# Hybrid decoder step: a new order of masks, row sums, roots and exponentials

## The chip, the cores and the metric

The kernel runs on one core of a Trainium2 chip. The metric is the device time of one execution in microseconds, the median of three runs. The core's engines work side by side and are tied by semaphores: TensorE (PE in the profile; PEld are its weight loads), VectorE (DVE), ScalarE (ACT), GpSimd (POOL) and SyncE (SP), which issues most of the DMAs.

## The reference

Two layers of a decoder trunk, for a prompt of 2048 tokens and a batch of 8 x 4 sampled tokens, in float32:

```
for each layer:
  h = RMSNorm(x);  p = h @ w_in                  # 1024 -> 3328 columns
  A: q, k = rotary(RMSNorm(q) g_q), rotary(RMSNorm(k) g_k)    # 8 query heads, 2 key heads of 64
     s = mask(q k^T) / 8                         # window of 128: two blocks of 128 keys
     m = max(max(s), sink);  p = exp(s - m);  o = p v / (sum(p) + exp(sink - m))
  B: retention in chunks of 128 with a state, 4 heads of 128, then RMSNorm of each head
  x = x + concat(silu(g_A) o, silu(g_B) ret) @ w_out
```

The outputs are x of both parts, the keys and values of the window, and the states of B. RMSNorm(x) is x / sqrt(mean(x^2) + 1e-6).

## The kernel before

A layer has four phases, each with its own block of weights: A (attention), B0 and B1 (two retention heads each), O (the output projection). In each the rows pass in 17 steps: the 16 tiles of 128 prompt rows, and one step for the 32 sampled rows. Products are made of float16 halves: a value is split into a high half (ScalarE) and a low half (VectorE), and three matmuls stand for one. While one phase runs, VectorE and ScalarE convert the next phase's weights in the same way (`w_low`, L924, and `w_high`, L1710): in A the block of B0, in steps 8 to 15, two pieces a step.

Each engine has its own program, a list written out by hand, and waits on semaphores; nothing is reordered when it runs. A step of phase A (`a_step` in each engine's program) works on three tiles at once. For tile s it projects queries, keys, values and gate. For tile t = s - 1 it splits queries and keys (`a_lo`, L1025 and L1027), multiplies them into scores (PE, L640), masks them and takes the row maximum (`a_softmax`, `a_mask`, L1096), and exponentiates (ScalarE, `a_exp`, L1780), with each row's sum as a by-product. For tile u = s - 2 it multiplies probabilities by values (PE, L680) and scales the result by one over the row sum and by the gate (`a_mix_head`, L1171). The 8 heads are worked on in two groups of 4; group 0 has its scores in S0 and S1 and its product in OB, group 1 in X0 and X1 and in TK.

Between exponentials and that product the probabilities are split (`a_phi`, L1796 and L1801, and `a_plo`, L1053 and L1058) and turned by a DMA transposition from SP's queue (`prob_T`, L2219). The split halves of group 0 lie on the same memory as the masked scores of its heads 0 and 1, so the masks of the next tile wait for the landing of the transposition (semaphore `a_tp[0]`, named a_probsT_landed0 in the lists below).

One over the row sum is a chain of three small VectorE instructions for each group (`a_rr_link`: L1121 adds the sink's term, L1124 takes the reciprocal, L1128 scales). The normalization of tile s needs one over a square root, of which VectorE makes a first guess on the float's bits and three Newton steps (`rsqrt`, `rsqrt_link`, `rsqrt1`). It is a chain too: each link waits for the one before, by a semaphore. In phase A the links are laid between the heads of `a_mix_head`, so that something is done while a link is on its way. In `b_mix` (phases B0 and B1), `p_rstd` (prologue) and `h_rstd` (normalization between the layers) the chain stands by itself. The guess takes three instructions:

```
ch(V.tensor_scalar(y.bitcast(I32), x.bitcast(I32), 1, None, ALU.logical_shift_right))
V.tensor_scalar(x, x, -0.5, None, ALU.mult)
ch(V.tensor_scalar(y.bitcast(I32), y.bitcast(I32), -1.0, MAGIC, ALU.mult, ALU.add))
```

At the end of a step VectorE multiplies the gate (`gate`, L1039) by the projection, for which ScalarE has taken the tanh (`a_tanh`, L1746); then come `a_plo` of group 0 (L1053) and the second piece of weights (L924). In layer 0, steps 4 to 12 end with a part of the prologue (`p_low`, L1364).

Of the kernel before, what the change touches and what calls it, by code (L numbers as in the profile page):

```python
# [175 lines left out]
class Chain:  # L176
# [3 lines left out]
    def __init__(self, eng, sem, links, times):  # L180
        self.eng, self.sem, self.links, self.base, self.n = eng, sem, links, times * links, 0
# [16 lines left out]
def trunk(nc, x_prompt, x_sample, cache_k, cache_v, state_ret, w_in, w_out, norm_g, q_g, k_g, sinks,  # L198
          rope_ap, rope_as, rope_bp, rope_bs, mask_a, mask_s, decay, decay_s, cols, ident,
          y_p, y_s, nk_p, nv_p, nst_p, nk_s, nv_s, nst_s, mixed):  # L200
    with ExitStack() as ctx:
# [662 lines left out]
        def _(v):  # L864
            V = nc.vector

            def rsqrt(ch, x, y, t):
# [9 lines left out]
            def rsqrt_link(ch, x, y, t, i):  # L877

                ch.wait()
                if i == 0:  # L880
                    ch.put(V.tensor_scalar(y.bitcast(I32), x.bitcast(I32), 1, None, ALU.logical_shift_right))
                    V.tensor_scalar(x, x, -0.5, None, ALU.mult)
                elif i == 1:
                    ch.put(V.tensor_scalar(y.bitcast(I32), y.bitcast(I32), -1.0, MAGIC, ALU.mult, ALU.add))
# [383 lines left out]
            def b_mix(ph, L, s):  # L1268
# [69 lines left out]
            def h_rstd(L, s):  # L1338
# [10 lines left out]
            def p_rstd(j):  # L1349
# [68 lines left out]
            def layer(L, last):  # L1418
# [24 lines left out]
                def a_step(s, k=None):  # L1443
# [25 lines left out]
                    ch = a_land_k(L, s)
                    if not u.sample:  # L1470
                        a_mix_open(L, u, 0, m0)
# [1005 lines left out]
```

## Time and profile before

| | |
|---|---|
| median of 3 runs | 1894.53 us (1891.21 to 1897.59) |
| profiled execution | 1895.16 us, of which the span from first to last instruction is 1893.3 us |
| busy in the span | PE 92%, PEld 50%, DVE 73%, ACT 44%, POOL 4% |
| chain that ended last, by engine | PE 49%, DVE 28%, DMA 7%, ACT 5%, issue 4% |
| granted clock of TensorE, mean | 0.982 of full speed |
| PE waits for VectorE's query half (L640 <- L1027) | 22.3 us, 13 times, longest 4.6 us |

Phase A of layer 0 lies at about 75 to 393 us of the span, B0 and B1 at 393 to 800, O at 800 to 1000; layer 1 follows with A at 1000 to 1305, B0 and B1 to 1715, and O. A row's duration overlaps the next where an engine is pipelined, so the distance between two starts says more than a duration, and busy shares are of one engine alone. "[0.99 <-PE TK L680]" behind a row is idle time of the engine in front of that instruction, and what ended it.

### The profile page before, as it was taken

Reading aid. Unit: us, or ns where it says so; the run is one execution under the profiler, and the core shown is the slowest. Engines: PE = TensorE matmul, PEld = TensorE weight load, DVE = VectorE, ACT = ScalarE, POOL = GpSimd, SP = SyncE. Lnnn points to the kernel's source line nnn. Section 1 sums busy time; section 2 is a strip of 40 time slices with the busy share of each in tenths; the row PEclk is TensorE's granted clock in tenths of the full one; section 3 lists DMA queues with packets and bytes.
Section 4 is the critical chain, followed back from the end, with each engine's and each line's share of the span. In section 5 each row is a group of like instructions: output and inputs, shape, how many; then the busy total and the mean of one; then the engine's idle time right before and its main releaser. Section 6 shows DMA issues by size and latency. Waiting matters only on the chain.

```text
span 1893.3 us, 35728 instructions
## 1 busy us (share of the span) xinstructions
PE 1750.9 (92%) x11512; PEld 947.6 (50%) x11512; DVE 1386.8 (73%) x4768; ACT 825.1 (44%) x1917; POOL 68.5 (4%) x108
## 2 busy tenths in 40 slices
PE   0787899999999999979998989999999999999999
PEld 0354555554555555533444555555555555555444
DVE  4768999988665766678875899998766677667442
ACT  2555567653443344332443556666344333442010
POOL 3010000001000000021001000000100000000000
PEclk9799999999999999998999999999999999999999
DMA  5864455466114311179893454544711133115774
GB/s 153 208 173 87 84 111 105 96 136 163 31 33 126 83 34 33 42 220 265 246 264 127 80 101 95 111 106 88 194 34 33 35 118 87 34 33 134 207 214 144
DMA packets 419519, 220.92 MB, mean 117 GB/s; under 512 B 360256, under 2 KB 391168, under 8 KB 419264
## 3 DMA queue, kind: packets, MB, share of 16 engines
q1 hardware_dynamic: 346336, 168.41, 36.8%
q0 software_dynamic: 9728, 35.66, 5.8%
q10 hardware_dynamic: 63360, 15.74, 5.0%
q8 instruction: 41, 0.67, 0.1%
q14 instruction: 54, 0.44, 0.1%
HBM read 88.75 MB, written 49.68 MB: 73 GB/s over the span
## 4 chain that ended last, share of the span: by engine, by line
PE 49%; DVE 28%; DMA 7%; ACT 5%; issue 4%; SPq 2%; DVEq 0%; ACTq 0%; POOL 0%
PE PB L550 21%; PE PA L550 21%; DMA r<-r 6%; DVE r L1096 2%; DVE r L1053 2%; DVE w_mx L907 2%; PE OB L724 1%; PE S L742 1%; PE S L704 1%; PE OB L732 1%; DVE mix L1171 1%; DVE r L1058 1%; ACT w_a L1780 1%; DVE w_a L924 1%; DVE w_b L924 1%
## 5 line engine op out<-in xcount | busy, mean ns | idle before, releaser
L550 PE MATMUL PB<-w_a,hT 128*128 128x512 f16 (+1 forms) x1920 | 402.9, 363 | 0.0
L550 PE MATMUL PA<-w_a,hT 128*128 128x512 f16 (+1 forms) x1920 | 401.9, 360 | 1.0 <-DVE land L1039 1.0
L550 PEld LDWEIGHTS PB<-w_a,hT 128*128 (+1 forms) x1920 | 186.2, 99 | 181.9 <-issue 15.0
L550 PEld LDWEIGHTS PA<-w_a,hT 128*128 (+1 forms) x1920 | 185.8, 99 | 177.3 <-issue 4.5
L550 PE MATMUL PA<-w_b,r 128*128 128x512 f16 x768 | 176.3, 387 | 12.3 <-DVE r L1335 7.2
L1863 ACT ACTIVATE w_a<-land 128x1024 uint16<-128x1024 uint16 x60 | 63.4, 1057 | 269.2 <-DVE land L1211 256.3
L550 PE MATMUL PB<-w_b,hT 128*128 128x512 f16 x768 | 175.9, 379 | 1.3 <-DVE r L1200 1.3
L550 PE MATMUL PB<-w_b,r 128*128 128x512 f16 x768 | 171.3, 379 | 1.7 <-DVE r L1329 0.9
L550 PE MATMUL PA<-w_b,hT 128*128 128x512 f16 x768 | 172.0, 379 | 0.0
L1780 ACT ACTIVATE r<-r,nm,unqk 128x256 f32<-128x256 f32 x192 | 112.6, 588 | 47.0 <-DVE sd L1109 47.0
L550 PEld LDWEIGHTS PA<-w_b,r 128*128 128x128 f16 x768 | 75.7, 100 | 108.2 <-DMA r<-r 13.0
L550 PEld LDWEIGHTS PB<-w_b,r 128*128 128x128 f16 x768 | 74.8, 98 | 92.4 <-DVE r L1335 1.5
L550 PEld LDWEIGHTS PB<-w_b,hT 128*128 (+1 forms) x768 | 74.7, 98 | 84.5 <-DVE r L1200 1.4
L550 PEld LDWEIGHTS PA<-w_b,hT 128*128 (+1 forms) x768 | 74.5, 98 | 84.6 <-issue 1.9
L1889 ACT ACTIVATE r<-r,minv 128x1024 f16<-128x1024 f32 (+1 forms) x34 | 39.0, 1148 | 147.8 <-DVE minv L1296 140.1
L1852 ACT ACTIVATE r<-w_a 128x1024 uint16<-128x1024 uint16 x60 | 82.1, 1369 | 32.8 <-DMA w_a<-w_a 32.7
L1039 DVE SCALAR_TENSOR_TENSOR land<-land,PB 128x256 f32<-128x256 f32 (+2 forms) x50 | 25.3, 505 | 96.8 <-ACT land L1832 91.8
L1039 DVE SCALAR_TENSOR_TENSOR land<-land,PA 128x256 f32<-128x256 f32 (+3 forms) x52 | 26.6, 512 | 81.6 <-ACT land L1832 79.3
L576 PE MATMUL PA<-w_a,hT 128*32 128x256 f16 (+1 forms) x336 | 22.0, 343 | 55.3 <-DVE w_a L924 54.4
L1335 DVE SCALAR_TENSOR_TENSOR r<-PB,mdd,r 128x512 f32<-128x512 f32 x32 | 23.9, 748 | 64.0 <-PE PB L550 63.7
L1710 ACT ACTIVATE w_b<-w_b,w_gs (+1 forms) x64 | 46.4, 725 | 23.1 <-DVE w_b L924 16.1
L1310 DVE SCALAR_TENSOR_TENSOR r<-r,minv 128x1024 f16<-128x1024 f32 (+1 forms) x34 | 43.4, 1278 | 17.2 <-ACT r L1889 17.1
(268 smaller groups left out, 2863.7 us busy)
## 6 DMA issues: line engine op xcount, KB each, us to landing
out<-r SPq DMA_DIRECT2D x40, 512.0 KB, 4.7
r<-mixed SPq DMA_DIRECT2D x32, 512.0 KB, 4.1
w_b<-in_w_in POOLq DMA_DIRECT2D x16, 512.0 KB, 8.7
mixed<-mix SPq DMA_DIRECT2D x32, 256.0 KB, 2.0
mixed<-mix SPq DMA_DIRECT2D x64, 128.0 KB, 1.8
w_a<-in_w_in POOLq DMA_DIRECT2D x16, 512.0 KB, 8.0
w_b<-in_w_out POOLq DMA_DIRECT2D x16, 512.0 KB, 7.7
r<-in_x_prompt SPq DMA_DIRECT2D x16, 512.0 KB, 4.4
```

Source lines behind the costliest of these rows:

```text
L550: last = nc.tensor.matmul(out[0:s.rows, 0:n], lhs, w16(ph, k, p, wpart), start=(k == 0 and part == 0 and wpart == 0), stop=(k == KT - 1 an ...
L907: last = V.tensor_reduce(w_mx[:, k:k + 1], raw(L, kind, k), AX.X, ALU.max, apply_absolute_value=True)
L924: V.scalar_tensor_tensor(out=w16(kind, k, c, 1), in0=raw(L, kind, k, c), scalar=w_gs[:, run(k, 1)], in1=w16(kind, k, c, 0), op0=ALU.mult, ...
L1039: V.scalar_tensor_tensor(out=th, in0=th, scalar=1.0, in1=src, op0=ALU.add, op1=ALU.mult).then_inc(dve_piece, 1)
L1053: V.scalar_tensor_tensor(out=ph16[0][:, 1, :], in0=r1[:, 1536:2560], scalar=P_TOP, in1=ph16[0][:, 0, :], op0=ALU.mult, op1=ALU.subtract).t ...
L1096: return V.tensor_tensor_reduce(out=prob_q[g][h // 2][:, h % 2 * 256:h % 2 * 256 + 256], in0=(SS, XX)[g][h // 2][:, (h % 2) * 256:(h % 2) ...
L1310: V.scalar_tensor_tensor(out=m[0:r, 1, :], in0=mxt[0:r, b, :], scalar=minv[0:r, b:b + 1], in1=m[0:r, 0, :], op0=ALU.mult, op1=ALU.subtract ...
L1710: A.activation(w16(kind, k, c, 0), raw(L, kind, k, c), ACT.Copy, scale=w_gs[:, run(k, 1)]).then_inc(w_hi, 1)
L1780: A.activation(x, x, ACT.Exp, scale=unqk[:, 0:1], bias=nm[:, g, h:h + 1], accum_out=rsum[:, g, h:h + 1])
L1852: last = A.activation(qkT.bitcast(U16).rearrange("p (n e) -> p e n", e=2), plT, ACT.Copy)
L1863: A.activation(pl, land[:, lpar(ph, s), 0:512].bitcast(U16).rearrange("p (n e) -> p e n", e=2), ACT.Copy).then_inc(b_pl, 1)
L1889: A.activation(mh_of(s)[0:r, 0, :], mxt[0:r, b, :], ACT.Copy, scale=minv[0:r, b:b + 1]).then_inc(o_hi, 1)
```

## The change

Four edits. (1) `a_softmax` masks heads 2 and 3 of a group first, and the wait for the landed transposition stands behind them, ahead of heads 0 and 1. (2) The row sums of both groups are one chain of three links on eight columns, at the places where group 0's links were; it begins when both groups' exponentials are done. (3) The mean square is made as -0.5 times its value, and the root's first guess is one instruction on its bits with another constant; the chain is one link shorter and two instructions fewer. The heads of group 1 in `a_mix_head` begin one link earlier, behind the fifth. (4) On ScalarE `a_exp` of group 1 stands ahead of the second `w_high` of a step.

```
-MAGIC = 1597463007.0
+MAGIC = 519526879.0
-RSQRT_LINKS = 2 + 3 * NEWTON
-RSQRT1_LINKS = 2 + 2 * NEWTON
+RSQRT_LINKS = 1 + 3 * NEWTON
+RSQRT1_LINKS = 1 + 2 * NEWTON
...
-                ch(V.tensor_scalar(y.bitcast(I32), x.bitcast(I32), 1, None, ALU.logical_shift_right))
-                V.tensor_scalar(x, x, -0.5, None, ALU.mult)
-                ch(V.tensor_scalar(y.bitcast(I32), y.bitcast(I32), -1.0, MAGIC, ALU.mult, ALU.add))
+                ch(V.tensor_scalar(y.bitcast(I32), x.bitcast(I32), -0.5, MAGIC, ALU.mult, ALU.add))
...
-                    ch.put(V.tensor_scalar(ss[0:r, :], ss[0:r, :], 1.0 / A_DIM, EPS, ALU.mult, ALU.add))
+                    ch.put(V.tensor_scalar(ss[0:r, :], ss[0:r, :], -0.5 / A_DIM, -0.5 * EPS, ALU.mult, ALU.add))
...
-                if not s.sample and not (s.fixed and L == 0 and s.first):
-                    if g == 0:
-                        alone(v, a_tp[0], 16 * tn(L, s))
-                    else:
-                        alone(v, a_pl, 2 * tn(L, s))
+                if g == 1 and not s.sample and not (s.fixed and L == 0 and s.first):
+                    alone(v, a_pl, 2 * tn(L, s))
...
-                    for h in range(A_GROUP):
-                        last = a_mask(s, g, h)
-                    ch.put(last)
+                    a_mask(s, g, 2)
+                    a_mask(s, g, 3)
+                    if g == 0 and not (s.fixed and L == 0 and s.first):
+                        alone(v, a_tp[0], 16 * tn(L, s))
+                    a_mask(s, g, 0)
+                    ch.put(a_mask(s, g, 1))
...
+            def a_rr_both(L, s):
+                n = 2 * an(L, s)
+                v.wait_ge(a_ex, n + 2)
+                return Chain(v, ch_amx, 6, an(L, s), by=2)
+
+            def a_rr_both_link(ch, i):
+                if i == 0:
+                    ch.put(V.tensor_tensor(rr[:, :, :], rsum[:, :, :], es[:, :, :], ALU.add))
+                elif i == 1:
+                    ch.wait()
+                    ch.put(V.reciprocal(rr[:, :, :], rr[:, :, :]))
+                else:
+                    ch.wait()
+                    ch.put(V.tensor_scalar(rr[:, :, :], rr[:, :, :], cs["A"][:, 3:4], None, ALU.mult))
...
                     a_exp(L, t, 0)
                     a_phi(L, t, 0)
+                    a_exp(L, t, 1)
                     if k is not None:
                         w_high(L, "B0", k, 1)
-                    a_exp(L, t, 1)
                     a_tanh(L, s)
```

In `a_step` and in the last step of phase A the calls of `a_rr_link` for group 0 become those of `a_rr_both_link`, those for group 1 go.

The first place where it moves instructions is VectorE in step 9 of layer 0, between the last low half of the probabilities (L1058, L1051 now) and the masks of group 1 (from X0 or X1). ISA is a mask with its row maximum, and the row `mr` behind each stores that maximum. Before:

```order
L1058 SCALAR_TENSOR_TENSOR r1<-w_a,r1 128x512
L1121 TENSOR_TENSOR rr<-rsum,es 128x4 [waits a_probs]
L1045 SCALAR_TENSOR_TENSOR r2<-land,cs_A,r2 128x128 [waits a_v_hi]
L1124 RECIPROCAL rr<-rr 128x4 [waits chain_a_mix]
L1096 ISA r1,mr<-S0,t_ma 128x256 [waits a_scores,a_probsT_landed0]
```

Now:

```order
L1051 SCALAR_TENSOR_TENSOR r1<-w_a,r1 128x512
L1038 SCALAR_TENSOR_TENSOR r2<-land,cs_A,r2 128x128 [waits a_v_hi]
L1089 ISA r1,mr<-S1,t_ma 128x256 [waits a_scores]
L1089 ISA mr 128x1
L1089 ISA r1,mr<-S1,t_ma 128x256
L1089 ISA mr 128x1
L1089 ISA r1,mr<-S0,t_ma 128x256 [waits a_probsT_landed0]
```

Two links of group 1's sums are gone, and the wait for the transposition stands two masks later.

The second place is VectorE in the same step, from the third head of group 0 (mix<-OB) to the second of group 1 (mix<-TK), with the links of the root (ss, rs, rt) and one piece of weights (w_b) between them. Before:

```order
L881 TENSOR_SCALAR rs<-ss 128x10 [waits chain_a_norm]
L882 TENSOR_SCALAR ss<-ss 128x10
L1171 SCALAR_TENSOR_TENSOR mix<-OB,rr,land 128x64
L884 TENSOR_SCALAR rs<-rs 128x10 [waits chain_a_norm]
L1171 SCALAR_TENSOR_TENSOR mix<-OB,rr,land 128x64
L886 TENSOR_TENSOR rt<-rs 128x10 [waits chain_a_norm]
L924 SCALAR_TENSOR_TENSOR w_b<-w_b,w_gs 128x512 [waits w_hi]
L888 TENSOR_TENSOR rt<-rt,ss 128x10 [waits chain_a_norm]
L890 SCALAR_TENSOR_TENSOR rs<-rt,rs 128x10 [waits chain_a_norm]
L1171 SCALAR_TENSOR_TENSOR mix<-TK,rr,land 128x64 [waits a_pv,chain_a_mix]
```

Now:

```order
L879 TENSOR_SCALAR rs<-ss 128x10 [waits chain_a_norm]
L1179 SCALAR_TENSOR_TENSOR mix<-OB,rr,land 128x64
L881 TENSOR_TENSOR rt<-rs 128x10 [waits chain_a_norm]
L1179 SCALAR_TENSOR_TENSOR mix<-OB,rr,land 128x64
L883 TENSOR_TENSOR rt<-rt,ss 128x10 [waits chain_a_norm]
L917 SCALAR_TENSOR_TENSOR w_b<-w_b,w_gs 128x512 [waits w_hi]
L885 SCALAR_TENSOR_TENSOR rs<-rt,rs 128x10 [waits chain_a_norm]
L1179 SCALAR_TENSOR_TENSOR mix<-TK,rr,land 128x64 [waits a_pv,chain_a_mix]
```

One unwaited instruction (L882) and one waited link are gone ahead of the first head from TK; behind that head both lists hold the same.

The third place is ScalarE in a step of layer 0 with weights: `a_phi` of group 0 (r1<-r1), the four exponentials of group 1 with the sink's (es), the piece of weights (w_b) and the tanh (land). Before:

```order
L1796 ACTIVATE r1<-r1 128x1024 [waits a_probs]
L1710 ACTIVATE w_b<-w_b,w_gs 128x512 [waits w_lo,w_scales]
L1780 ACTIVATE r1,rsum<-r1,nm,unqk 128x256 [waits a_masked]
L1780 ACTIVATE r1,rsum<-r1,nm,unqk 128x256
L1780 ACTIVATE w_a,rsum<-w_a,nm,unqk 128x256 x2
L1783 ACTIVATE es<-sd 128x4
L1746 ACTIVATE land<-PB,cs_A 128x512 [waits a_mixed,pe_piece]
```

Now:

```order
L1795 ACTIVATE r1<-r1 128x1024 [waits a_probs]
L1779 ACTIVATE r1,rsum<-r1,nm,unqk 128x256 [waits a_masked]
L1779 ACTIVATE r1,rsum<-r1,nm,unqk 128x256
L1779 ACTIVATE w_a,rsum<-w_a,nm,unqk 128x256 x2
L1782 ACTIVATE es<-sd 128x4
L1709 ACTIVATE w_b<-w_b,w_gs 128x512 [waits w_lo,w_scales]
L1745 ACTIVATE land<-PB,cs_A 128x512 [waits a_mixed,pe_piece]
```

The conversion, with its wait for VectorE's piece (w_lo), stands behind the exponentials now, still ahead of the tanh.

## Rows read from the trace of the kernel before

**Rows 1.** Busy time by stretch: length, then busy us (instructions) of each engine, clock

```profile
238.09:326.97 88.88, 83.87 (x751) 49.94 (x748) 86.13 (x332) 63.25 (x157) 0.00 (x0) 1.00 0.51 102
1148.55:1289.66 141.11, 135.35 (x1194) 78.59 (x1192) 130.66 (x522) 92.07 (x241) 0.00 (x0) 1.00 0.50 104
452.54:610.42 157.88, 157.88 (x834) 86.19 (x832) 100.86 (x368) 65.50 (x150) 4.58 (x9) 1.00 0.24 61
```

**Rows 2.** Timeline of PE, step 9 of layer 0: start, duration, instruction, idle before

```profile
256.91 0.28 PE L640 MATMUL S<-kT_hi,r 64*128 64x256 f16 x2 [0.96 <-DVE r L1027]
...
264.56 0.86 PE L680 MATMUL TK<-r 128*128 128x64 f16 x24
265.26 1.46 PE L550 MATMUL PB<-w_a,hT 128*128 128x512 f16 x6
...
274.67 0.28 PE L640 MATMUL S<-kT_hi,r 64*128 64x256 f16 x2 [0.91 <-DVE r L1027]
```

**Rows 3.** Timeline of DVE, the same step

```profile
259.42 0.15 DVE L1121 TENSOR_TENSOR rr<-rsum,es 128x4 f32<-128x4 f32 x1
259.49 0.34 DVE L1045 SCALAR_TENSOR_TENSOR r<-land,cs_A,r 128x128 f16<-128x128 f32 x1
259.75 0.17 DVE L1124 RECIPROCAL rr<-rr 128x4 f32<-128x4 f32 x1
259.88 0.42 DVE L1096 CUSTOM_DVE_ANT_0 r<-S,t_ma 128x256 f32<-128x256 f32 x1
...
260.57 0.42 DVE L1096 CUSTOM_DVE_ANT_0 r<-S,t_ma 128x256 f32<-128x256 f32 x1
...
261.71 0.22 DVE L1128 TENSOR_SCALAR rr<-rr,cs_A 128x4 f32<-128x4 f32 x1
261.91 0.43 DVE L1096 CUSTOM_DVE_ANT_0 r<-X,t_ma 128x256 f32<-128x256 f32 x1
...
264.73 0.17 DVE L882 TENSOR_SCALAR ss<-ss 128x10 f32<-128x10 f32 x1
264.80 0.28 DVE L1171 SCALAR_TENSOR_TENSOR mix<-OB,rr,land 128x64 f32<-128x64 f32 x1
...
266.00 0.16 DVE L888 TENSOR_TENSOR rt<-rt,ss 128x10 f32<-128x10 f32 x1
266.20 0.17 DVE L890 SCALAR_TENSOR_TENSOR rs<-rt,rs 128x10 f32<-128x10 f32 x1
266.29 0.28 DVE L1171 SCALAR_TENSOR_TENSOR mix<-TK,rr,land 128x64 f32<-128x64 f32 x1
...
269.94 0.69 DVE L1039 SCALAR_TENSOR_TENSOR land<-land,PB 128x512 f32<-128x512 f32 x1 [0.18 <-ACT land L1746]
...
273.54 0.16 DVE L1121 TENSOR_TENSOR rr<-rsum,es 128x4 f32<-128x4 f32 x1
```

**Rows 4.** Timeline of ACT, the same step

```profile
264.40 1.06 ACT L1796 ACTIVATE r<-r 128x1024 f16<-128x1024 f32 x1
266.18 0.72 ACT L1710 ACTIVATE w_b<-w_b,w_gs 128x512 f16<-128x512 f32 x1 [0.72 <-DVE w_b L924]
...
269.24 0.66 ACT L1746 ACTIVATE land<-PB,cs_A 128x512 f32<-128x512 f32 x1
```

**Rows 5.** Chain of waits, step 9 of layer 1: start, us, what

```profile
1164.01 1.23 DVE r L1053
...
1165.49 5.29 DMA r<-r
```

**Rows 6.** Timeline of DVE, step 9 of layer 1: the first mask

```profile
1170.97 0.42 DVE L1096 CUSTOM_DVE_ANT_0 r<-S,t_ma 128x256 f32<-128x256 f32 x1 [1.01 <-DMA r<-r]
```

**Rows 7.** Timeline of DVE, step 6 of layer 0: the first head from TK

```profile
209.44 0.28 DVE L1171 SCALAR_TENSOR_TENSOR mix<-TK,rr,land 128x64 f32<-128x64 f32 x1 [0.99 <-PE TK L680]
```

**Rows 8.** Timeline of PE, end of phase A in layer 1

```profile
1316.78 1.47 PE L550 MATMUL PB<-w_b,hT 128*128 128x512 f16 x6 [1.30 <-DVE r L1200]
```

**Rows 9.** Waits of PE in the whole span: us in total, times, longest

```profile
PE OB L724 <- DVE r L1222: 6.5, 5, 1.9
```

More of the change, by code:

```diff
@@ L176, with __init__ @@
 class Chain:
-    def __init__(self, eng, sem, links, times):
-        self.eng, self.sem, self.links, self.base, self.n = eng, sem, links, times * links, 0
+    def __init__(self, eng, sem, links, times, by=1):
+        self.eng, self.sem, self.links, self.base, self.n, self.by = eng, sem, links, times * links, 0, by
     def __call__(self, ins):
@@ L187, in put @@
     def put(self, ins):
-        self.n += 1
-        ins.then_inc(self.sem, 1)
+        self.n += self.by
+        ins.then_inc(self.sem, self.by)
     def wait(self):
@@ L880, in rsqrt_link @@
                 if i == 0:
[L881 to L884, printed above, removed]
+                    ch.put(V.tensor_scalar(y.bitcast(I32), x.bitcast(I32), -0.5, MAGIC, ALU.mult, ALU.add))
+                elif i % 3 == 1:
+                    ch.put(V.tensor_tensor(t, y, y, ALU.mult))
                 elif i % 3 == 2:
-                    ch.put(V.tensor_tensor(t, y, y, ALU.mult))
-                elif i % 3 == 0:
                     ch.put(V.tensor_tensor(t, t, x, ALU.mult))
@@ L892, in rsqrt1 @@
             def rsqrt1(ch, x, y, t):
-                ch(V.tensor_scalar(y.bitcast(I32), x.bitcast(I32), 1, None, ALU.logical_shift_right))
-                V.tensor_scalar(x, x, -0.5, None, ALU.mult)
-                ch(V.tensor_scalar(y.bitcast(I32), y.bitcast(I32), -1.0, MAGIC, ALU.mult, ALU.add))
+                ch(V.tensor_scalar(y.bitcast(I32), x.bitcast(I32), -0.5, MAGIC, ALU.mult, ALU.add))
                 for _ in range(NEWTON):
@@ L1274, in b_mix @@
                 ch(V.tensor_tensor(oms[0:r, :], oss[0:r, :], t_cols[0:r, cc + h0:cc + h0 + 2], ALU.mult))
-                ch(V.tensor_scalar(oms[0:r, :], oms[0:r, :], EPS, None, ALU.add))
+                ch(V.tensor_scalar(oms[0:r, :], oms[0:r, :], EPS, -0.5, ALU.add, ALU.mult))
                 rsqrt(ch, oms[0:r, :], oy[0:r, :], ot[0:r, :])
@@ L1342, in h_rstd @@
                 v.wait_ge(h_sq, hn(L, s) + 1)
-                ch(V.tensor_scalar(xms[0:r, 0:1], xss[0:r, 0:1], 1.0 / D_MODEL, EPS, ALU.mult, ALU.add))
+                ch(V.tensor_scalar(xms[0:r, 0:1], xss[0:r, 0:1], -0.5 / D_MODEL, -0.5 * EPS, ALU.mult, ALU.add))
                 y = xy[0:r, b:b + 1]
@@ L1354, in p_rstd @@
                 v.wait_ge(h_sq, n + g)
-                ch(V.tensor_scalar(pms[0:r, cols], pss[0:r, cols], 1.0 / D_MODEL, EPS, ALU.mult, ALU.add))
+                ch(V.tensor_scalar(pms[0:r, cols], pss[0:r, cols], -0.5 / D_MODEL, -0.5 * EPS, ALU.mult, ALU.add))
                 rsqrt(ch, pms[0:r, cols], py[0:r, cols], pt[0:r, cols])
@@ L1453, in a_step @@
                     else:
-                        m0 = a_rr(L, u, 0)
-                        a_rr_link(u, 0, m0, 0)
+                        m = a_rr_both(L, u)
+                        a_rr_both_link(m, 0)
                         a_lo(L, t)
-                        a_rr_link(u, 0, m0, 1)
+                        a_rr_both_link(m, 1)
                         a_land_q(L, s)
-                        a_rr_link(u, 0, m0, 2)
+                        a_rr_both_link(m, 2)
                         a_plo(L, u, 1)
-                        m1 = a_rr(L, u, 1)
-                        a_rr_link(u, 1, m1, 0)
                         a_vlow(L, u)
-                        a_rr_link(u, 1, m1, 1)
                     a_softmax(L, t, 0)
-                    if not u.sample:
-                        a_rr_link(u, 1, m1, 2)
                     a_softmax(L, t, 1)
@@ L1470, in a_step @@
                     if not u.sample:
[L1471 removed]
+                        a_mix_open(L, u, 0, m)
                         a_mix_head(u, 0, 0)
@@ L1548, in layer @@
                 F = mid(STEPS - 1)
-                m0 = a_rr(L, E - 1, 0)
-                a_rr_link(E - 1, 0, m0, 0)
+                m = a_rr_both(L, E - 1)
+                a_rr_both_link(m, 0)
                 a_lo(L, E)
-                a_rr_link(E - 1, 0, m0, 1)
+                a_rr_both_link(m, 1)
                 a_plo(L, E - 1, 1)
-                a_rr_link(E - 1, 0, m0, 2)
+                a_rr_both_link(m, 2)
                 a_vlow(L, E - 1)
-                m1 = a_rr(L, E - 1, 1)
-                for i in range(3):
-                    a_rr_link(E - 1, 1, m1, i)
                 a_softmax(L, E, 0)
@@ L1561, in layer @@
                 b_rope("B0", L, T0)
-                a_mix(L, E - 1, 0, m0)
+                a_mix(L, E - 1, 0, m)
                 a_plo(L, E, 0)
-                a_mix(L, E - 1, 1, m1)
+                a_mix(L, E - 1, 1, m)
                 a_vlow(L, E)
```

11 lines of the change are left out of this document (5 added, 6 removed).

## The prediction

> **What bounds the kernel now.** I read the busy time by stretch first, since the shares of the whole span mix phases with different limits. In phase B0 TensorE is busy for all of 157.88 us [rows 1]: nothing that VectorE saves there can show. In phase A it is otherwise. Five steps of layer 0 (steps 8 to 12, counted from one write of kT_lo to the next) take 88.88 us, 17.78 each, with VectorE busy 17.23 and TensorE 16.77 of it; eight steps of layer 1 (8 to 15) take 141.11 us, 17.64 each, with TensorE at 16.92 and VectorE only at 16.33 [rows 1]. So layer 0 is short of VectorE, and layer 1 of neither engine.
>
> Next I read one step of layer 0 on both engines. The scores (S<-kT_hi) start 0.96 us late at 256.91 and 0.91 us late at 274.67, both times behind VectorE's L1027 [rows 2]. From one to the other are 17.76 us; less the wait and the 0.16 by which the tail of a row reaches over the next start (264.56 + 0.86 against 265.26), TensorE needs 16.69 us for a step. That is the floor. VectorE's rows between them lie nearly end to end [rows 3]; the one gap that the view marks is 0.18 before the gate (L1039), for the tanh of ScalarE. That tanh starts at 269.24, since the exponentials of group 1 stand behind a weight conversion, which itself waited 0.72 us for VectorE's w_low [rows 4].
>
> Layer 1 I read from the chain of waits: the transposition r<-r that starts at 1165.49 takes 5.29 us [rows 5], and until it has landed VectorE sits 1.01 us before its first mask [rows 6]. It is issued when VectorE's L1053 at the step's end is done, so this is a loop: first mask, the rest of VectorE's step, transposition, first mask.
>
> **The change part by part.** Row sums. The three links of group 1 go, and those of group 0 work on 8 columns instead of 4. What a removed instruction gives back is the distance to the next start, not its duration: L1121 at 259.42 to L1045 at 259.49 is 0.07; L1124 at 259.75 to the mask at 259.88 is 0.13; L1128 at 261.71 to the next mask at 261.91 is 0.20 [rows 3]. The last two stand ahead of masks that have waits of their own to pass, which may take the same time without them. So 0.07 to 0.40; I take 0.25. Four more columns add nothing that these rows could show.
>
> Root. L882 goes (0.07 to the next start), and one link of the chain, so that the head from TK (266.29) no longer stands behind L890, which starts 0.20 after L888 [rows 3]: 0.27 in an interleaved step. The new first guess has the form of the L884 that it replaces. In a bare chain the same two go: 0.27 for each root.
>
> Here a wall has to be looked at. The head from TK is the first that needs the second probability product. It runs from 264.56 to 265.42 [rows 2], and the head starts at 266.29 [rows 3]: 0.87 us of room for the 0.52 that is saved ahead of it. In steps 3 to 7 of layer 0, where no weights are converted, there is none: in step 6 VectorE already waits 0.99 us there [rows 7], and behind that head both orders hold the same links. Those steps gain nothing.
>
> Masks. Heads 2 and 3 no longer wait for the transposition. Two masks take 0.69 (259.88 to 260.57, [rows 3]). In layer 0 nothing waits there, so it is worth nothing, and the wait that now stands between masks may cost 0 to 0.1. In layer 1 it takes 0.69 out of the loop through the transposition.
>
> Exponentials first. They no longer wait for w_low, so they start as soon as ScalarE's L1796 is done, about 1.4 us earlier; the conversion behind them, 0.72, still leaves the tanh some 0.7 earlier [rows 4]. The gate's wait of 0.18 goes [rows 3]. What is behind the conversion on ScalarE is that tanh alone, and VectorE asks for the converted weights only after gate and L1053.
>
> Together a layer-0 step saves 0.27 + 0.25 - 0.05 + 0.18 = 0.65 of VectorE's time, with the bounds 0.27 + 0.07 - 0.10 + 0.18 = 0.42 and 0.27 + 0.40 + 0.18 = 0.85; the scores' wait of 0.91 to 0.96 has room for it. 5 x 0.65 = **3.3** (2.1 to 4.3). Steps 13 to 16 already run at TensorE's pace.
>
> Layer 1: VectorE's busy time falls to about 15.9, the loop through the transposition loses 0.69 + 0.27 and up to 0.2, and TensorE's 16.69 to 16.92 is next. Late there are the two probability products, which still wait for their transpositions. Between 0.4 and 0.95 a step; I take 0.70: 8 x 0.70 = **5.6** (3.2 to 7.6).
>
> End of phase A, layer 1: TensorE waits 1.30 us for the rotation of phase B0, whose instructions stand behind the masks [rows 8]; these finish 0.69 earlier: **0.7**.
>
> Sample steps of B0 and B1, in both layers: three roots follow one another on VectorE ahead of L1222, for which TensorE's L724 waits, five times with 6.5 us in all and 1.9 at the longest [rows 9]. Four of the five are these places: 4 x 3 x 0.27 = **3.2** (1.5 if the landing of a transposition decides there).
>
> Lone roots that something waits for (prologue, step 4 of layer 0, the sample's root at the start of layer 1, the normalization between layers, the entries of phase O): eight of 0.27, of which I count five: **1.4** (0 to 2.2). The roots inside B0, B1 and O lie beside a full TensorE: nothing.
>
> Sum: 3.3 + 5.6 + 0.7 + 3.2 + 1.4 = 14.2. The profiled execution took 1895.2 (span 1893.3), which is 0.6 above the median of 1894.5; 1895.2 - 14.2 = 1881.0, so 1880 as a median.
>
> One rule speaks for more. The row shows starts 0.07 apart where no wait stands between, while durations are 0.15 to 0.22 [rows 3]. The Trainium skill (VectorE: DVE Perf Modes, The DRAIN you can't avoid) says that the next Vector instruction does not start until the pipe is empty, that semaphores cost nothing, and that only the count of operations matters. By that the five instructions would give back five durations, 0.88, and a step would reach the floor: 18 us in all instead of 14.2. The trace speaks against it: 0.07 unwaited and 0.20 waited.
>
> **Rivals.** *More comes back.* If the masks' own waits hide nothing and layer 1 follows TensorE, both stretches come to the floor, 5 x 0.94 (the scores' whole wait) and 8 x 0.95: 4.7 + 7.6 + 0.7 + 3.2 + 1.4 = 17.6, **1877**. For it: TensorE is ready 0.9 early at each score [rows 2]. Against: layer 1 has jitter in its transpositions.
>
> *The transposition stays the bound in layer 1.* The products need the landing too, and heads 2 and 3 free VectorE alone. For it: TensorE's busy time leaves 0.7 us a step in which it waits for something [rows 1]. Against: the loop starts at L1053, which comes earlier with everything in front of it. If only 0.2 a step is left there: 14.2 - 4.0 = 10.2, **1885**; with the sample places at 1.5 and no lone root, 1888.
>
> *Slower: the joined sums hold up the step.* They wait for both groups' exponentials, and they are the first instruction of a step, with kT_lo, the query's low half and so the scores behind them in VectorE's queue. Now group 1's exponentials end at about 269.3, where the tanh begins [rows 4], and the next step's first sum starts at 273.54 [rows 3]. The wait decides only if they end 4.2 us later than now; the new order ends them 1.4 earlier. To outweigh the saving it would have to hold 13 steps by 1.2 us each: 1895 + 13 x 0.5 = **1902**.
>
> *It does not do what it says* (the masks wait anyway, the tanh is late for another reason): only the roots are left: 0.27 x 13 + 3.2 + 1.4 = 8.1, **1887**.
>
> **How the numbers follow.** The forecast 0.55 (its own range 1876 to 1887), more 0.15, transposition 0.17, not as said 0.08, slower 0.05. Predicted 1880. A range of 1872 to 1889 takes in all but the slower case and strays. A measurement of this kernel tells about 0.3% from no change, 5.7 us: faster means below 1888.8. The forecast and "more" lie there nearly whole, the transposition and "not as said" for four fifths: 0.87 faster, 0.09 the same, 0.04 slower.
>
> **What would show it.** In layer 0, steps 8 to 12 at 17.0 to 17.3 us with the scores' wait at 0.2 to 0.5; no gap before the gate. In layer 1, steps near 16.95, no gap at a first mask, and what waits remain in front of the probability products. Steps 5 to 7 of layer 0 unchanged, with a longer wait ahead of the head from TK. In the sample steps L724's longest wait at 1.1 instead of 1.9. It is wrong if layer-1 steps stay above 17.3, if a gap of VectorE appears ahead of the row sums, or if masks 2 and 3 are followed by a new gap as long as the one they fill.

## The result, and the profile after

The changed kernel took 1868.8 us (median of 4 runs, 1867.3 to 1874.9) against 1896.1 of the kernel before (4 runs): a ratio of 0.986, interval 0.9839 to 0.9881. Run again in the experiments it took 1867.1 against 1893.2, 0.9855 (0.9832 to 0.9878). So the change gives back 26 to 27 us, where 14.2 were forecast; the sign was right, and the time lies 3 us below the range. One run of e6 below, at 6441.7 us against 1869 to 1882 of its other five, is left out of its figures.

The page's head and its busy times:

```profile
span 1867.7 us, 35408 instructions
...
PE 1738.8 (93%) x11512; PEld 946.5 (51%) x11512; DVE 1346.9 (72%) x4432; ACT 823.9 (44%) x1917; POOL 68.5 (4%) x108
```

Busy time by stretch, columns as in [rows 1], for steps 8 to 12 of layer 0 and 8 to 15 of layer 1:

```profile
238.56:323.61 85.05, 83.11 (x745) 49.50 (x743) 82.95 (x307) 61.97 (x155) 0.00 (x0) 1.00 0.55 107
1134.88:1267.49 132.61, 132.39 (x1193) 79.63 (x1192) 125.02 (x482) 91.32 (x240) 0.00 (x0) 1.00 0.54 111
```

The first stretch was 88.88 and is 85.05 long, 17.01 a step. TensorE is busy for 83.11 of it and VectorE for 82.95; VectorE still sets the pace, since TensorE goes on waiting for it ahead of the scores of each step, as the next rows show. The second was 141.11 and is 132.61, 16.58 a step, and TensorE is busy for all of it but 0.2 us.

TensorE in step 10 of layer 0, which answers to [rows 2]:

```profile
273.64 0.28 PE L640 MATMUL S<-kT_hi,r 64*128 64x256 f16 x2 [0.23 <-DVE r L1020]
...
281.18 0.86 PE L680 MATMUL TK<-r 128*128 128x64 f16 x24
...
290.65 0.28 PE L640 MATMUL S<-kT_hi,r 64*128 64x256 f16 x2 [0.28 <-DVE r L1020]
```

VectorE in the same step, which answers to [rows 3]:

```profile
272.50 0.16 DVE L1118 TENSOR_TENSOR rr<-rsum,es 128x8 f32<-128x8 f32 x1
...
276.15 0.34 DVE L1038 SCALAR_TENSOR_TENSOR r<-land,cs_A,r 128x128 f16<-128x128 f32 x1
276.42 0.42 DVE L1089 CUSTOM_DVE_ANT_0 r<-S,t_ma 128x256 f32<-128x256 f32 x1
...
281.19 0.17 DVE L879 TENSOR_SCALAR rs<-ss 128x10 int32<-128x10 int32 x1
...
282.46 0.17 DVE L885 SCALAR_TENSOR_TENSOR rs<-rt,rs 128x10 f32<-128x10 f32 x1
282.54 0.28 DVE L1179 SCALAR_TENSOR_TENSOR mix<-TK,rr,land 128x64 f32<-128x64 f32 x1
...
285.77 0.23 DVE L1012 TENSOR_TENSOR land<-r 128x80 f32<-128x80 f32 x1
285.92 0.68 DVE L1032 SCALAR_TENSOR_TENSOR land<-land,PA 128x512 f32<-128x512 f32 x1
...
289.51 0.16 DVE L1118 TENSOR_TENSOR rr<-rsum,es 128x8 f32<-128x8 f32 x1
```

No gap stands before the gate (L1032) any more, and the scores' wait is down from 0.91 to 0.23. The joined sum takes 0.16 for 8 columns, as it did for 4. ScalarE shows why the gate is free: the exponentials follow L1795 at once, the weight conversion comes behind them, and the tanh starts 12.37 us into the step, where in the step of [rows 4] it was 13.39 (269.24 less the 255.85 at which that step begins).

```profile
280.94 1.06 ACT L1795 ACTIVATE r<-r 128x1024 f16<-128x1024 f32 x1
281.90 0.58 ACT L1779 ACTIVATE r<-r,nm,unqk 128x256 f32<-128x256 f32 x1
...
284.33 0.70 ACT L1709 ACTIVATE w_b<-w_b,w_gs 128x512 f16<-128x512 f32 x1
284.95 0.66 ACT L1745 ACTIVATE land<-PA,cs_A 128x512 f32<-128x512 f32 x1
```

In layer 1 the first mask follows its predecessor without the gap of [rows 6]:

```profile
1171.64 0.35 DVE L1038 SCALAR_TENSOR_TENSOR r<-land,cs_A,r 128x128 f16<-128x128 f32 x1
1171.90 0.42 DVE L1089 CUSTOM_DVE_ANT_0 r<-S,t_ma 128x256 f32<-128x256 f32 x1
```

In step 6 of layer 0 the head from TK waits 1.21 instead of 0.99 [rows 7], and the wait at the end of layer 1's phase A is 0.61 instead of 1.30 [rows 8]; but in e8, a second profile of the kernel before, the same wait is 0.27, so what became of it is not shown:

```profile
208.50 0.28 DVE L1179 SCALAR_TENSOR_TENSOR mix<-TK,rr,land 128x64 f32<-128x64 f32 x1 [1.21 <-PE TK L680]
```

```profile
1293.56 2.76 PE L550 MATMUL PB<-w_b,hT 128*128 128x512 f16 x12 [0.61 <-DVE r L1208]
```

In e8:

```profile
1312.78 1.47 PE L550 MATMUL PB<-w_b,hT 128*128 128x512 f16 x6 [0.27 <-DVE r L1200]
```

TensorE's waits at the sample steps, total, times and longest, against [rows 9]; the second row is ScalarE's exponentials, which come right behind:

```profile
PE S L704 <- ACT r L1851: 4.5, 5, 1.8
PE OB L724 <- DVE r L1230: 3.7, 4, 1.2
```

TensorE runs the same instructions in the same order in both kernels, so the span can be cut at the same instructions. Lengths in us of the two profiles of before (the first, and e8 below) and the two of the changed kernel (the first, and e5):

| stretch (us in the first profile of before) | before | e8 | after | e5 | mean gain | forecast |
|---|---|---|---|---|---|---|
| to step 7 of layer 0 (0 to 238) | 238.2 | 237.0 | 238.6 | 236.6 | 0.0 | part of the lone roots |
| steps 8 to 12 (238 to 328) | 89.9 | 89.9 | 86.1 | 86.1 | 3.8 | 3.3 |
| steps 13 to 16 (328 to 393) | 64.9 | 64.9 | 63.4 | 63.4 | 1.5 | 0 |
| B0 and B1 (393 to 800) | 407.3 | 407.7 | 402.3 | 403.8 | 4.4 | 1.6 |
| O (800 to 1000) | 199.9 | 201.8 | 201.0 | 197.3 | 1.7 | lone roots |
| layer 1 to step 7 (1000 to 1149) | 148.5 | 145.3 | 144.1 | 145.1 | 2.3 | lone roots |
| steps 8 to 15 (1149 to 1290) | 141.1 | 140.8 | 132.6 | 132.5 | 8.4 | 5.6 |
| step 16 (1290 to 1305) | 15.7 | 15.7 | 14.7 | 14.7 | 1.0 | 0 |
| B0 and B1 (1305 to 1710) | 404.8 | 403.1 | 402.5 | 402.2 | 1.6 | 0.7 + 1.6 |
| O (1710 to 1890) | 178.5 | 178.5 | 177.8 | 178.1 | 0.6 | lone roots (1.4 in all) |

The gains add to 25.3. Stretches that were steady in both kernels (steps 8 to 16) differ by their gain; O and the starts of the layers scatter by 2 to 4 us between profiles of one kernel.

### The profile page after: what moved, and what is told of

It is laid out like the page before. It is cut to its first block, busy times and chain, and to the rows that moved or that the text cites. A ratio compares the mean times of both kernels' runs of the same rounds, so it can differ in the third digit from the quotient of the medians.

```text
span 1867.7 us, 35408 instructions
## 1 busy us (share of the span) xinstructions
PE 1738.8 (93%) x11512; PEld 946.5 (51%) x11512; DVE 1346.9 (72%) x4432; ACT 823.9 (44%) x1917; POOL 68.5 (4%) x108
## 4 chain that ended last, share of the span: by engine, by line
PE 65%; DVE 17%; DMA 7%; issue 3%; SPq 3%; ACT 2%; ACTq 0%; POOL 0%; DVEq 0%
PE PA L550 28%; PE PB L550 27%; DMA r<-r 4%; PE S L704 1%; DVE w_mx L900 1%; PE OB L724 1%; PE S L742 1%; PE OB L732 1%; DMA w_a<-w_a 1%; PE TK L680 1%; DVE mix L1179 1%; PE S L640 1%; DMA hT<-w_b 1%; DVE r L1046 1%; PE X L640 1%
## 5 line engine op out<-in xcount | busy, mean ns | idle before, releaser
L550 PE MATMUL PB<-w_a,hT 128*128 128x512 f16 (+1 forms) x1920 | 397.2, 359 | 0.4 <-DVE land L974 0.4
L550 PEld LDWEIGHTS PB<-w_a,hT 128*128 (+1 forms) x1920 | 184.5, 98 | 178.5 <-issue 7.1
L1862 ACT ACTIVATE w_a<-land 128x1024 uint16<-128x1024 uint16 x60 | 63.4, 1057 | 253.7 <-DVE land L1219 242.5
L1032 DVE SCALAR_TENSOR_TENSOR land<-land,PB 128x256 f32<-128x256 f32 (+2 forms) x50 | 25.2, 504 | 100.1 <-ACT land L1831 96.1
L1032 DVE SCALAR_TENSOR_TENSOR land<-land,PA 128x256 f32<-128x256 f32 (+3 forms) x52 | 26.6, 511 | 85.4 <-ACT land L1831 83.6
L917 DVE SCALAR_TENSOR_TENSOR w_b<-w_b,w_gs (+1 forms) x64 | 47.9, 748 | 8.4 <-ACT w_b L1709 7.0
```

The source lines that it names most:

```text
L550: last = nc.tensor.matmul(out[0:s.rows, 0:n], lhs, w16(ph, k, p, wpart), start=(k == 0 and part == 0 and wpart == 0), stop=(k == KT - 1 an ...
L917: V.scalar_tensor_tensor(out=w16(kind, k, c, 1), in0=raw(L, kind, k, c), scalar=w_gs[:, run(k, 1)], in1=w16(kind, k, c, 0), op0=ALU.mult, ...
L1032: V.scalar_tensor_tensor(out=th, in0=th, scalar=1.0, in1=src, op0=ALU.add, op1=ALU.mult).then_inc(dve_piece, 1)
L1862: A.activation(pl, land[:, lpar(ph, s), 0:512].bitcast(U16).rearrange("p (n e) -> p e n", e=2), ACT.Copy).then_inc(b_pl, 1)
```

## The experiments

**Each edit alone, on the kernel before.**

e1, the root:

```diff
-ch(V.tensor_scalar(y.bitcast(I32), x.bitcast(I32), 1, None, ALU.logical_shift_right))
-V.tensor_scalar(x, x, -0.5, None, ALU.mult)
-ch(V.tensor_scalar(y.bitcast(I32), y.bitcast(I32), -1.0, MAGIC, ALU.mult, ALU.add))
+ch(V.tensor_scalar(y.bitcast(I32), x.bitcast(I32), -0.5, MAGIC, ALU.mult, ALU.add))
...
```

> The kernel before with the root change alone (one-instruction guess, one link fewer, heads of group 1 one link earlier). Theory A, the prediction's own sum: 0.27 us in each of 13 interleaved steps (3.5), 3.2 in the sample steps and 1.4 of lone roots, 8.1 in all: ratio 0.9957. Theory B, from the trace of the changed kernel: a wait of TensorE that goes takes more with it than its own length, namely the half-clock stretch behind it (about 1.7 us each behind the two sample waits of 1.93 us, about 1.6 each behind three waits at the sample's root and in the prologue) and 0.16 us of a row's tail: 14 to 17 us, ratio 0.991 to 0.9925. In its trace B wants the wait ahead of the sample's L724 in B0 and B1 of both layers near 1.1 and full clock behind it.

1881.3 us, ratio 0.9938 (0.9917 to 0.996), 11.7 us: between theory A's 8.1 and B's 14 to 17, and the interval reaches to A's 0.9957, so the time does not decide. The waits ahead of L724 in B1 are 1.13, with full clock behind them, as B wants. But a step of layer 0 gains 0.09 and not 0.27:

```profile
236.96:325.39 88.43, 83.81 (x751) 50.02 (x748) 84.87 (x321) 63.19 (x156) 0.00 (x0) 1.00 0.52 103
```

VectorE shows where the rest went, ahead of the gate (L1032):

```profile
286.35 0.69 DVE L1032 SCALAR_TENSOR_TENSOR land<-land,PA 128x512 f32<-128x512 f32 x1 [0.40 <-ACT land L1738]
```

It waits 0.40 for the tanh in each of the five steps, where before it waited 0.18 [rows 3] in four of them.

e2, the sums:

```diff
-m0 = a_rr(L, u, 0)
-m1 = a_rr(L, u, 1)
+m = a_rr_both(L, u)
...
```

> The kernel before with the joined row sums alone. Theory A (prediction): 0.25 us (0.07 to 0.40) in each of the five VectorE-bound steps of layer 0, and at most as much in the eight of layer 1: 1.3 to 3.3 us, ratio 0.9983 to 0.9993. Theory B (waits take their tails and clock with them): the same in layer 0, where the scores still wait, since a wait that only gets shorter keeps its tail; nothing at the sample places: ratio 0.998 to 0.9995. The rival 'slower' of the prediction (the joined sums wait for group 1's exponentials): 1.2 us longer steps with a gap ahead of L1118's successor, ratio above 1.003.

1891.4 us, ratio 0.9988 (0.9968 to 1.0008): 2.3 us, not told apart from nothing by the times, but the step of layer 0 tells it:

```profile
237.18:325.05 87.87, 83.66 (x750) 49.94 (x747) 84.55 (x316) 63.03 (x156) 0.00 (x0) 1.00 0.51 103
```

17.57 instead of 17.78, 0.20 a step where 0.25 was taken. No gap precedes the sums, so the forecast's slower rival is out. The three removed rows have durations of 0.15, 0.17 and 0.22 [rows 3], 0.54 together, and the step lost 0.20. The Trainium skill (VectorE: DVE Perf Modes, Rules for kernel authors) tells to minimize the count of operations and not the semaphores. Read as the prediction read it, with a whole duration for each operation, the step should have lost 0.54; so read, the trace does not bear it out. The section that the prediction named, The DRAIN you can't avoid, adds that an instruction which is not held starts earlier; with this the 0.07 of [rows 3] agrees, and the prediction had left that sentence out.

e3, the masks:

```diff
-for h in range(A_GROUP):
-    last = a_mask(s, g, h)
+a_mask(s, g, 2)
+a_mask(s, g, 3)
+if g == 0 and not (s.fixed and L == 0 and s.first):
+    alone(v, a_tp[0], 16 * tn(L, s))
...
```

> The kernel before with the order of the masks alone. Theory A (prediction): nothing in layer 0, 0.4 to 0.69 us in each of the eight looped steps of layer 1 and 0.7 at the end of the phase: 4 to 6 us, ratio 0.997 to 0.998. Theory B: the mask order takes the transposition out of the loop, so TensorE's short waits in layer 1 (S<-eye 0.14 to 0.39 and OB<-r 0.13 to 1.17) nearly go, each with its 0.16 of tail: 6 to 8 us, ratio 0.9958 to 0.997. Rival 'transposition stays the bound': under 2 us, ratio above 0.999.

1888.3 us, ratio 0.9971 (0.9955 to 0.9987), 5.5 us, inside A, whose bound it nearly meets. Steps 8 to 15 of layer 1 take 17.23 instead of 17.64:

```profile
1144.26:1282.07 137.81, 133.88 (x1194) 79.03 (x1193) 130.42 (x522) 92.11 (x241) 0.00 (x0) 1.00 0.51 106
```

e4, the exponentials:

```diff
+a_exp(L, t, 1)
 if k is not None:
     w_high(L, "B0", k, 1)
-a_exp(L, t, 1)
```

> The kernel before with the exponentials of group 1 ahead of the weight conversion alone. Theory A (prediction): the 0.18 us gap ahead of the gate goes, in 5 steps of layer 0 (0.9) and up to 0.2 in 8 of layer 1: 0.9 to 2.5 us, ratio 0.9987 to 0.9995. Theory B: the same, without any change of clock stretches. Both: no gap of VectorE ahead of the gate, tanh about 0.7 us earlier in the step.

1892.5 us, ratio 0.9997 (0.9974 to 1.0019): too little for the times to tell. The gap before the gate is gone in all five steps, and a step of layer 0 is 17.54, 0.23 less:

```profile
235.01:322.73 87.72, 83.59 (x749) 49.86 (x747) 85.72 (x331) 62.42 (x156) 0.00 (x0) 1.00 0.52 104
```

Alone, the four gain 11.7 + 2.3 + 5.5 + 0.6 = 20 us. Together they gain 26 to 27.

**The whole again, and before again.** Neither e5 nor e8 has an edit.

> The changed kernel once more, nothing altered, for its size over more runs and for a second profile. Theory A (half-clock stretches belong to particular waits, so the change removed them for good): the ratio stays at 0.986 and the places that ran at full clock in the first profile (behind the sample's L724 in B0 and B1, at the sample's root of layer 1, in the prologue) do so again. Theory B (they come by chance in either kernel, since e2 and e4 show waits of 1.92 and 1.94 us ahead of L724 both with and without one): some of these places are slow this time, others not, and the ratio comes out nearer 0.988 to 0.989, about the 15 us of shorter waits and the tails behind them and little more.

1867.1 us, 0.9855: the size stands. B's 0.988 to 0.989 is out, and so is the thought that the first profiles had been lucky.

> The kernel before once more, nothing altered, for a second profile. Theory A (half clock belongs to particular waits): slow again behind the sample's L724 of B0 and B1 in layer 0 (1.7 us), in B0 of layer 1 likewise, at the sample's root of layer 1 (3.2 in two stretches) and in the prologue. Theory B (by chance): at least two of these four places run at full clock this time, and TensorE's waits at the same places have the lengths of the first profile within 0.2 us.

One run: 1891.0 us. Behind two of the waits that had half clock in the first profile (L724 in B1 of layer 0, the sample's keys in layer 1) the clock is full this time, behind L724 in B1 of layer 1 it is half again (0.58). So half clock is a chance at such a wait, as B says.

**One edit taken back from the whole.** e6, without the exponentials' new place:

```diff
-a_exp(L, t, 1)
 if k is not None:
     w_high(L, "B0", k, 1)
+a_exp(L, t, 1)
```

> The changed kernel with the exponentials of group 1 put back behind the weight conversion. Theory A (prediction, each term by itself): a step of layer 0 loses the 0.18 us of the gate again, 17.19 instead of 17.01, and layer 1 nothing or 0.2: ratio 0.998 or more to the changed kernel. Theory B (the tanh holds up the gate, so without this edit the root's 0.27 is swallowed by it): steps of layer 0 at 17.35 to 17.45 with 0.5 us or more of VectorE's wait ahead of the gate, layer 1 at 16.8 to 17.0: 4 to 6 us slower than the changed kernel, a ratio of about 0.989 to 0.991 to the kernel before.

1873.6 us (median of five runs), ratio to before 0.989 (0.9861 to 0.992): the edit that alone was worth 0.6 us, give or take 4, is worth 5 to 7 in company. In the profile, steps 8 to 16 of layer 0 and 8 to 15 of layer 1 hold 5.0 of it. The five steps of layer 0 are 17.50 each against 17.01, and the 0.40 before the gate is back:

```profile
285.70 0.69 DVE L1032 SCALAR_TENSOR_TENSOR land<-land,PA 128x512 f32<-128x512 f32 x1 [0.40 <-ACT land L1745]
```

Theory B is shown for layer 0: with the tanh late, what the root saves on VectorE is waited away there. A step gains 0.28 against the kernel before, no more than sums and masks alone (0.20 and 0.07).

The profile of e6 also has the longest of all waits at L704, outside the edited part:

```profile
661.93 0.80 PE L704 MATMUL S<-r 128*128 128x128 f32 x2 [4.87 <-ACT r L1851]
```

Behind it the clock is half (0.50 in the next 4 us), and B0 and B1 of layer 0 take 6.7 us longer than in the changed kernel; those of layer 1 take 2.0 less.

e12, without the root, made from before with the edits of e2, e3 and e4:

> The changed kernel without the root change: joined row sums, order of the masks and exponentials first, on the kernel before. Theory A (prediction, terms by themselves): the roots are worth 8.1 us, so this stands at 1867 + 8 = 1875, ratio about 0.990. Theory B (the roots are worth more in company, since the other three edits clear the waits that swallow them, and shorter waits bring fewer half-clock stretches): 11 to 16 us, ratio 0.9915 to 0.994; steps of layer 0 at 17.2 to 17.3, of layer 1 at 16.7 to 16.9.

1881.0 us, ratio 0.9927 (0.9901 to 0.9954), 13.8 us, where A wanted 1875 and 0.990; the root is then worth 12 to 14 in company and 11.7 alone, against 8.1 forecast. The stretches of layers 0 and 1:

```profile
239.87:326.61 86.74, 83.39 (x747) 49.73 (x746) 84.19 (x317) 62.26 (x156) 0.00 (x0) 1.00 0.52 105
1142.33:1276.49 134.16, 132.46 (x1190) 79.13 (x1189) 126.50 (x498) 91.10 (x240) 0.00 (x0) 1.00 0.53 109
```

In these the root is worth 1.7 (86.74 to 85.05) and 1.6 us (134.16 to 132.6), and 0.6 more in steps 13 to 16. Some 9 us of it lie elsewhere, where TensorE waits for roots: cut as in the table above, e12 takes 5.6 us longer than the changed kernel in B0 and B1 of both layers (406.3 and 404.7 against 403.0 and 402.4), where the sample steps are. That is one profile of e12, and two profiles of one kernel differ by up to 1.8 us in these stretches.

**What a wait of TensorE costs.** e9, e10 and e11 are one kernel, the changed one with idle work in VectorE's queue:

```diff
+def idle(n):
+    for _ in range(n):
+        V.tensor_reduce(junk[:, k:k + 1], t_dec[...][:, 0:320], AX.X, ALU.max)
...
+idle(1)        # layer 1, ahead of the sample's a_norm
...
+idle(2)        # B0 and B1, ahead of the sample's b_mix
```

> The changed kernel with VectorE held up at three kinds of place: one idle reduction of 320 columns ahead of the sample's root at the start of layer 1, two ahead of the sample's root in B0 and B1 of both layers, so that TensorE's waits there have their old lengths again (2.6 us for the sample's keys, 1.9 ahead of L724 in B1). In the profiles so far half clock followed these three waits in 8 of 15 cases without the root change and in none of 15 with it. Theory A (the length of the wait decides): half clock of 1.6 us or more comes back at one or two of the three places in a profile, and the kernel loses the delays and that: 3 to 7 us against the changed kernel. Theory B (something else of the change keeps the clock up, or chance did): the three places stay at full clock, and 1.5 to 2.5 us are lost.

> The same kernel as e9 for a second profile: theory A wants half clock behind one or two of the three waits, theory B behind none.

> The same kernel as e9 for a third profile. Over the three profiles theory A wants half clock in at least three of nine cases, theory B in none or one.

e9: 1874.3 us, ratio 0.9894 (0.9867 to 0.9922), some 6 to 7 us lost; e10 and e11, one run each, took 1868.3 and 1879.0. The waits have their old lengths (1.91 to 1.92 and 2.61), and half clock came back behind 2, 1 and 2 of the three: 5 of 9, theory A. In e9, at L724 in B1 of layer 0 and behind the sample's keys of layer 1 (the number after the five engines is the granted clock):

```profile
646.90:650.70 3.80, 3.79 (x16) 2.94 (x17) 2.40 (x3) 2.29 (x8) 0.00 (x0) 0.55 0.91 300
1004.90:1011.60 6.70, 6.70 (x20) 3.52 (x18) 0.00 (x0) 2.08 (x6) 0.00 (x0) 0.50 0.02 7
```

The same places in the changed kernel:

```profile
645.90:648.10 2.20, 2.17 (x16) 1.80 (x17) 2.20 (x2) 0.80 (x2) 0.00 (x0) 1.00 0.47 155
1003.20:1005.20 2.00, 1.77 (x13) 1.17 (x11) 0.48 (x1) 1.92 (x6) 0.00 (x0) 1.00 0.49 165
```

The 16 instructions at the first place take 3.80 instead of 2.20, at 1.2 GHz for most of it instead of 2.4. Over all profiles, at these three waits: half clock in 9 of 18 cases where they are 1.92 to 2.05 and 2.6 (before, e8, e2, e3, e4, e12), in none of 12 cases where they are 1.10 to 1.14 and 2.2 (after, e5, e1, e6), in 5 of 9 where the length is put back.

**A shorter root still.** e7, the changed kernel with `NEWTON = 2`, so less exact roots:

```diff
-NEWTON = 3
+NEWTON = 2
...
```

> The changed kernel with two Newton steps instead of three in every root, so the roots are less exact; three links fewer in each. Theory A (VectorE still sets steps 8 to 12 of layer 0 and the sample places): these five steps fall from 17.01 to TensorE's 16.45 (2.8 us), the waits ahead of L724 of 1.14 to 1.16 go (3.4), 6 us below the changed kernel. Theory B (ScalarE's exponentials for L704 are next behind the sample places): 2.8 in layer 0, nothing in layer 1, whose steps stay at 16.5, and of the 3.4 at the sample places one half comes back as a longer wait of L704 for ScalarE: 3 to 4.5 us below the changed kernel.

1851.6 us (1845.4 to 1861.5), ratio 0.9784 (0.9753 to 0.9814): the fastest of all, 13 to 15.5 below the changed kernel, where A wanted 6 and B 3 to 4.5. Both counted too little. The parts that they named came: steps 8 to 12 fall to 16.74 each, layer 1 to TensorE's pace, and the waits of L724 in B1 are gone, while those for ScalarE (L704) stay at 4.6 us in all. What neither had is the clock at the start of steps 6 and 7 of layer 0, whose scores wait 2.00 and 2.51 here and 2.61 and 3.02 in the changed kernel. In e7:

```profile
197.00:201.00 4.00, 3.88 (x62) 3.07 (x63) 4.00 (x15) 0.62 (x2) 0.00 (x0) 1.00 0.44 101
216.30:220.30 4.00, 3.89 (x62) 3.06 (x63) 4.00 (x14) 0.62 (x2) 0.00 (x0) 1.00 0.08 16
```

In the changed kernel:

```profile
198.80:202.80 4.00, 3.96 (x35) 2.74 (x36) 4.00 (x14) 0.00 (x0) 0.00 (x0) 0.63 0.38 72
219.70:223.70 4.00, 3.96 (x31) 2.58 (x32) 4.00 (x14) 0.00 (x0) 0.00 (x0) 0.50 0.09 17
```

In 4 us behind the wait TensorE gets through 62 instructions at full clock and through 35 or 31 at half. Every other profile, 13 in all, has half clock behind both waits, which are 2.60 and 3.0 there. From the scores of step 4 to the end of step 7 e7 is 3.9 us shorter than the changed kernel, of which 1.5 is shorter waiting. This is not all: the profile of e7, one of its faster runs, is also 4.1 us shorter from the start of layer 1 to its step 7, where no clock had been lost in the changed kernel, and 2.4 and 5.1 in B0 and B1 of the two layers.

## Why the prediction was right about the sign and wrong about the size

**Right: the mechanisms.** The gap before the gate went, layer 0's steps came to 17.01, at the lower end of the forecast 17.0 to 17.3, the mask loop opened, steps 5 to 7 of layer 0 gained nothing, and the wait ahead of L724 in B1 came to 1.14 where 1.1 was named. The term for steps 8 to 12 of layer 0, 3.3 with bounds of 2.1 to 4.3, measured 3.8. Of the 11.1 us by which the profiles' 25.3 exceed the forecast, this term has 0.5, the eight steps of layer 1 have 2.8, the steps that were put at nothing 2.5, and the places where TensorE waits at roots, with the rotation, 5.3.

**Wrong: the floor of layer 1.** The step that failed first is "TensorE's 16.69 to 16.92 is next". Steps 8 to 15 gained 1.06 each, 8.4 in all, above the upper bound of 7.6, and ran at 16.36 to 16.91, five of the eight below the lower of the two floors. Both floors still held waits. e8, a step of layer 1 in the kernel before:

```profile
1193.09 4.05 PE L550 MATMUL PB<-w_a,hT 128*128 128x512 f16 x18
1197.44 0.33 PE L604 MATMUL S<-eye,land 128*128 128x128 f32 x1 [0.31 <-DVE land L1019]
```

The same place in the changed kernel:

```profile
1178.84 4.05 PE L550 MATMUL PB<-w_a,hT 128*128 128x512 f16 x18
1182.72 0.27 PE L604 MATMUL S<-eye,land 128*128 128x128 f32 x1
```

From one start to the next it is 4.35 with the wait and 3.88 without: the wait of 0.31 costs 0.47. The other 0.16 is the last row's tail, which lies beside the next row when nothing waits, and counts as busy when something does. So it is at all eleven waits that the first profile of before marks in these eight steps (0.18 to 1.17): set against the same two starts in e7, each costs its length and 0.16 or 0.17. With the same instructions TensorE's busy time fell from 135.35 [rows 1] to 132.39. I had taken that 0.16 off once, for the scores' wait in the step of layer 0, and then used TensorE's busy time as a floor in layer 1, where its short waits each hold a tail. Without any wait a step is 16.45: three of the eight have that length in the changed kernel and all eight in e7.

**Wrong: steps 13 to 16.** "Already run at TensorE's pace": I had looked at the scores alone. Steps 13 to 16 of layer 0 and step 16 of layer 1 gained 1.5 + 1.0. In the profile of before, step 14 still held a wait for a transposition ahead of TK, which is gone:

```profile
353.31 0.87 PE L680 MATMUL TK<-r 128*128 128x64 f16 x24 [0.93 <-DMA r<-r]
```

**Wrong: the price of a wait that TensorE has at a root.** The sample steps were put at 3.2 and the lone roots at 1.4, by the instructions that go from VectorE's chain. The stretches that hold them (B0 and B1, both O, the starts of both layers) gained 10.6, and 0.7 of that had been forecast for the rotation. e12 shows that it belongs to the root: of its 12 to 14 us some 9 lie outside phase A's regular steps, 5.6 of them in B0 and B1, where 3.2 had been put.

The waits themselves were priced about right. In B0 and B1 of both layers the idle times that the profiles mark on TensorE add to 13.9 and 14.6 us in the two profiles of before and to 10.3 and 10.9 in the two of the changed kernel: 3.7 less, with 3.2 and 0.7 forecast. But the stretches are 6.0 shorter. The other 2.4 is time in which TensorE was at work, and the clock accounts for it: half clock stood behind L724 of B1 in three of the four cases before and in none of the four after, and a case costs 1.6 us (3.80 against 2.20). At the start of layer 1 it is the same: 0.8 of the 2.3 is shorter waiting, and the half clock of the first profile cost 3.0 us (39.9 against 36.9 for the stretch of 40 us there, before against e8), 1.5 for a mean of two. So the term that failed counted a wait at its length alone, and what it left out is the clock behind it, 3.9 of the 5.3 in these four profiles. By the rates of all profiles it is some 3 us on average (half clock at these three waits in 9 of 18 cases and, with the shorter root, in none of 12), so a part of the 3.9 is how the two profiles of before happened to fall; at the layer's start a case cost between 1.2 us (e2) and 4.3 (e4), set against e3, which had none. It is not all gain: where the clock stays up, TensorE may wait for ScalarE's exponentials instead, 1.19 us at L704 in e5 and 2.90 in e1. What remains lies in O of layer 0, whose waits and half clock both scatter by several us, and was not settled.

**The edits were priced one by one, and they are not independent.** In layer 0 the terms 0.27, 0.25, -0.05 and 0.18 measured 0.09, 0.20, 0.07 and 0.23 alone, 0.59 together, and in company 0.77. The root's saving passes the gate only when the tanh is early. The sum held, but by luck of its parts. In layer 1 the four alone, 0.26 + 0.12 + 0.41 + 0.20 = 0.99 us a step, came out as 1.06 together; that each shortened one part of the same loop would explain this, but it is argued and not shown.

**The rivals.** "More comes back", 1877, was the right direction, and its bound was the same false floor. "The transposition stays the bound" is refuted by the missing gap and by steps of 16.58, "it does not do what it says" by ScalarE's rows, "slower" by e2.

## What to carry to other kernels

A busy share is no floor: each short wait makes the row ahead of it look longer, so take the pace from a stretch without waits, or count the tail (0.16 us here) with every wait that will go. Price a wait of TensorE with what stands behind it: where the rows behind such a wait run at half clock, shortening it may win more than its length. When several edits shorten one loop, find the join at which they meet (here the gate behind the tanh), since each alone may be waited away there.

## What the runs showed of the hardware

Half clock followed waits of 1.92 to 2.05 us and of 2.6 us at some executions and not at others of the same program, 14 of 27 cases with those put back, and never followed waits of 1.10 to 1.14 us. At the start of layer 1 it followed 2.6 in 5 of 9 cases and 2.2 in none of 4. At the start of steps 6 and 7 of layer 0 it followed 2.60 and 3.0 in 13 profiles out of 13, and neither 2.00 nor 2.51 in the one profile that had these. Waits of TensorE for ScalarE at L704 in B1 of layer 0 were followed by half clock at 2.22 us (e2) and 4.87 (e6), and not at 2.21 (e4) and 2.90 (e1). So no single length of wait parts the cases: 1.92 had half clock at one execution and full clock at another of the same program.
